# A bidirectional recurrence with tokens on partitions, and a head that loads the modulation weights in another order

**Profiler page.** One profiled execution on the slowest core, in us unless ns is written; L12 is line 12 of the kernel. 1 busy time (PEld: TensorE's weight loads), 2 busy tenths in 40 slices (PEclk: granted clock), 3 DMA queues, 4 the chain that ended last, 5 costly groups with the idle time before them and its releaser, 6 DMA issues.

```text
span 1336.3 us, 22359 instructions
## 1 busy us (share of the span) xinstructions
PE 1309.8 (98%) x8256; PEld 1105.9 (83%) x8256; DVE 583.3 (44%) x1105; ACT 684.6 (51%) x1056; POOL 707.5 (53%) x307
## 2 busy tenths in 40 slices
PE   5999999999999999999999999999999999999999
PEld 1688788777888888888777757999999987999999
DVE  3423686235444443400036465455532485556620
ACT  4561236344444444422137745666665667766652
POOL 0432002352544444454435211698899775798897
PEclk8999999999999999999999999999999999999999
DMA  9533733471333322353534351666666541566664
GB/s 358 189 95 95 265 130 142 157 273 58 111 98 101 99 94 94 126 204 98 170 137 142 95 205 52 230 196 194 191 202 209 177 139 61 192 198 193 189 206 126
DMA packets 60133, 210.19 MB, mean 157 GB/s; under 512 B 6432, under 2 KB 9760, under 8 KB 59936
## 3 DMA queue, kind: packets, MB, share of 16 engines
q1 hardware_dynamic: 59632, 207.52, 47.1%
q10 hardware_dynamic: 432, 1.70, 0.3%
HBM read 208.15 MB, written 1.05 MB: 157 GB/s over the span
## 4 chain that ended last, share of the span: by engine, by line
PE 94%; DVE 2%; ACT 1%; DMA 1%; SPq 1%; issue 1%; ACTq 0%; DVEq 0%
PE ps L351 74%; PE ps L478 2%; PE ps L1121 2%; PE ps L406 1%; PE ps L1115 1%; PE ps L1107 1%; PE ps L388 1%; PE ps L398 1%; PE ps L1478 1%; DMA raw<-wstream 1%; PE ps L1457 1%; SPq L313 1%; PE ps L1460 1%; PE ps L1101 1%; PE ps L1438 1%
## 5 line engine op out<-in xcount | busy, mean ns | idle before, releaser
L340 POOL TENSOR_TENSOR wlo<-raw,whi 128x1024 fp32r<-128x1024 f32 x291 | 695.2, 2406 | 613.6 <-ACT whi L335 612.8
L335 ACT ACTIVATE whi<-raw 128x1024 fp32r<-128x1024 f32 x291 | 306.5, 1056 | 214.2 <-PE ps L351 145.0
L351 PE MATMUL ps<-Hhi_,whi 128*128 128x256 f32 (+1 forms) x1336 | 388.6, 319 | 0.0
L351 PE MATMUL ps<-Hlo_,whi 128*128 128x256 f32 (+1 forms) x1336 | 384.6, 316 | 0.0
L351 PEld LDWEIGHTS ps<-Hhi_,whi 128*128 128x128 f32 x1336 | 250.9, 188 | 22.7 <-issue 4.6
L351 PEld LDWEIGHTS ps<-Hlo_,whi 128*128 128x128 f32 x1336 | 251.0, 188 | 19.9 <-issue 1.9
L351 PE MATMUL ps<-Hhi_,wlo 128*128 128x256 f32 (+1 forms) x1336 | 231.7, 316 | 0.0
L351 PEld LDWEIGHTS ps<-Hhi_,wlo 128*128 128x128 f32 x1336 | 194.4, 188 | 18.1
L351 PE MATMUL ps<-hidhi,whi 128*128 128x256 f32 (+1 forms) x528 | 151.1, 315 | 0.0
L351 PE MATMUL ps<-hidlo,whi 128*128 128x256 f32 (+1 forms) x528 | 150.7, 314 | 0.0
L774 ACT ACTIVATE u<-ps,par 128x256 f32<-128x256 f32 (+1 forms) x132 | 83.8, 635 | 114.5 <-PE ps L351 100.6
(11 more groups left out here) (331 smaller groups left out, 1605.1 us busy)
## 6 DMA issues: line engine op xcount, KB each, us to landing
raw<-wstream SPq DMA_DIRECT2D x367, 512.0 KB, 3.6
Haside_lo<-wstream SPq DMA_DIRECT2D x8, 512.0 KB, 5.7
Haside_hi<-wstream SPq DMA_DIRECT2D x8, 512.0 KB, 9.3
Paside<-wstream SPq DMA_DIRECT2D x4, 512.0 KB, 5.0
XT<-x_t SPq DMA_DIRECT2D x1, 1024.0 KB, 10.4
XT<-ctx_t SPq DMA_DIRECT2D x1, 1024.0 KB, 12.5
memx<-mem_t ACTq DMA_DIRECT2D x1, 1024.0 KB, 5.4
out_t<-XT SPq DMA_DIRECT2D x1, 640.0 KB, 6.2
```

The costliest lines, as they stand in the source:

```text
L335: nc.scalar.activation(whi[:, n % RING, :], raw[:, r % RAWS, :], ACT.Copy).then_inc(S["hi_ready"], 1)
L340: nc.gpsimd.tensor_tensor(wlo[:, r, :], raw[:, r, :], whi[:, n % RING, :].bitcast(F32), ALU.subtract).then_inc(S["lo_ready"], 1)
L351: mm = nc.tensor.matmul(o, a, b, start=start, stop=stop)
```

**Starting point.**

| what | value |
|---|---|
| time, median of 3 runs | 1339.4 us (1339.34 to 1344.83) |
| the profiled execution's own time; its span | 1338.25 us; 1336.3 us |
| TensorE busy in the span; TensorE in the chain that ended last | 98%; 94% |
| VectorE, ScalarE, GpSimd busy | 44%, 51%, 53% |
| first unit's products on TensorE; next, second unit's | from 7.70 us for 4.81 us; from 18.74 us |
| the norm's sum on TensorE | from 24.22 us for 1.13 us |
| granted clock, 10 to 20 us; 20 to 30 us; from 30 us | 0.73; 0.93; 1.00 |
| first tiles end; the gate's second product begins | 49.4 us; 50.77 us |
| recurrence, 8 passes | 139.6 to 219.3 us |
| one of its passes, 148.09 to 158.40 us in the chain of waits | 10.31 us |
| VectorE busy, 160 to 180 us | 17.16 us |

**Computes.**

```python
def ada_modulation(cond, w, b):
    m = jax.nn.silu(cond) @ w + b            # w: 1024 x 6144
    return jnp.split(m, 6, axis=-1)

def modulate(x, g, shift, scale):
    return rmsnorm(x, g) * (1 + scale[..., None, :]) + shift[..., None, :]
...
    q_dec = qc * jnp.exp(b)
    k_intra = kc * jnp.exp(-b)
    k_state = kc * jnp.exp(b_last - b)
    scores = jnp.where(mask, jnp.einsum('bnthd,bnshd->bnhts', q_dec, k_intra), 0.0)
    o_intra = jnp.einsum('bnhts,bnshv->bnthv', scores, vc)
    def step(S, xs):
        qd, ks, vv, bl = xs
        o = jnp.einsum('bthd,bhdv->bthv', qd, S)
        S = S * jnp.exp(bl)[..., None] + jnp.einsum('bthd,bthv->bhdv', ks, vv)
        return S, o
...
def gla_output(o, r, out_norm, w_out):
    B, L = o.shape[:2]
    o = rmsnorm(o, out_norm).reshape(B, L, GLA_HEADS * GLA_DV)
    return (o * jax.nn.silu(r)) @ w_out
```

**Change tried.** Head: units 0 and 2 are multiplied first (first batch), then the norm's first four chunks use them; units 1 and 3 are multiplied together after the fourth chunk's products of the first tiles. Unit 3 is loaded not into the ring but into the tile `gv`, which is free then. Ahead of the norm, and again ahead of the recurrence, ScalarE loads one table set that holds both the logarithm and the exponential.

Recurrence: the output has tokens on the partitions. Score products take the masked scores as the stationary side and 256 value columns as the moving one; state products take 64 tokens of the decayed query as the stationary side and the 256 columns of the state as the moving one. The sums of squares over 256 value channels come from ScalarE's accumulation, the inverse root scales the output as it is copied out (`stats`, `scaled`), and 32 transposes in eight groups of four (`out_turns`) bring the output back to channels on the partitions; before, sums came from VectorE's additions and eight matmuls with ones. Units 6 and 9, before at the start of the second pass and behind the fifth, now go between the score products and the state products of the second and the sixth pass.

```diff
@@ -64,7 +64,7 @@
     return [(n, n, 0, c) for n, c in STREAM if n in names]
-QUEUE = [unit(0, 0), unit(0, 1), unit(0, 2), ("gate", "gate", 0, 1), ("gq", "gq", 0, 1), unit(0, 3), ("gq_", "gq", 1, 3)] + whole("gk", "gv")
+QUEUE = [unit(0, 0), unit(0, 2), ("gate", "gate", 0, 1), ("gq", "gq", 0, 1), unit(0, 1), ("gq_", "gq", 1, 3)] + whole("gk", "gv")
 QUEUE += [unit(0, u) for u in range(4, 12)] + whole("gr") + [("gr_b", "gr_b", 0, 2), unit(1, 0), ("gr_c", "gr_b", 2, 2), unit(1, 1)] + whole("go")
@@ -86,18 +86,18 @@
     SRC += range(HOST[_host] + _first, HOST[_host] + _first + _count)
-ASIDE = [2, 3, 6, 7, 11]
-ASIDE_LOADED = {2: 128, 3: 128, 6: 256, 7: 256, 11: 320}
+ASIDE = [(0, 3), (1, 2), (1, 3), (1, 6), (1, 7), (1, 11)]
+ASIDE_LOADED = {(0, 3): 64, (1, 2): 192, (1, 3): 192, (1, 6): 320, (1, 7): 320, (1, 11): 384}
 ASIDE_SLOT = {}
 for _u in ASIDE:
-    _name, _host, _first, _count = unit(1, _u)
+    _name, _host, _first, _count = unit(*_u)
     ASIDE_SLOT[_u] = HOST[_host] + _first
 NRAW = len(SRC)
 assert sorted(SRC + [_s + _i for _s in ASIDE_SLOT.values() for _i in range(MOD_UNIT)]) == list(range(NSLOTS))
 TAKEN = list(range(NRAW))
-for _early, _unit in (("gate", "mod0_3"),):
+for _early, _unit in (("gate", "mod0_1"),):
     _before = range(RAW[_early], RAW[_unit])
...
@@ -314,17 +315,17 @@
         def load_aside(sp, u):
-            if u in (2, 3):
+            if u in ((1, 2), (1, 3)):
                 sp.wait_ge(S["slot_used"], used(START["go"] - 1))
-            elif u in (6, 7):
+            elif u in ((1, 6), (1, 7)):
                 sp.wait_ge(S["slot_used"], used(START["dn0"] - 1))
-            else:
+            elif u == (1, 11):
                 sp.wait_ge(S["a_o"], MH)
             for s in range(MOD_UNIT):
                 sp.dma_start(aside(u)[:, s, :], wstream[ASIDE_SLOT[u] + s]).then_inc(S["aside_in"], 16)
         def aside(u):
-            return {2: Haside_lo, 6: Haside_lo, 3: Haside_hi, 7: Haside_hi, 11: Paside}[u]
+            return {(0, 3): gv, (1, 2): Haside_lo, (1, 6): Haside_lo, (1, 3): Haside_hi, (1, 7): Haside_hi, (1, 11): Paside}[u]
         def hi_slot(act, n, i=0):
@@ -408,9 +409,9 @@
                     low_part(k - 1)
-                if k < 2 and norm == "mix0":
-                    mod_products(pe, 0, 3, (2 * k, 2 * k + 1))
-                if k == 2 and norm == "mix0":
+                if k == 3 and norm == "mix0":
+                    mod_products(pe, 0, 1)
+                    mod_products(pe, 0, 3)
                     mod_turn(pe, 1)
@@ -451,24 +452,24 @@
             nc.scalar.wait_ge(S["act_step"], counters["a"])
-        BATCHES = [(0, 0, 3), (0, 3, 4), (0, 4, 8), (0, 8, 12), (1, 0, 4), (1, 4, 8), (1, 8, 11), (1, 11, 12)]
+        BATCHES = [(0, (0, 2)), (0, (1, 3)), (0, (4, 5, 6, 7)), (0, (8, 9, 10, 11)), (1, (0, 1, 2, 3)), (1, (4, 5, 6, 7)), (1, (8, 9, 10)), (1, (11,))]
         MOD_BANK = {0: 2, 1: 3, 2: 7, 3: 7, 4: 7, 5: 2, 6: 7, 7: 7}
         def batch_of(layer, u):
-            return next(i for i, (L, a, b) in enumerate(BATCHES) if L == layer and a <= u < b)
+            return next(i for i, (L, units) in enumerate(BATCHES) if L == layer and u in units)
         def mod_products(pe, layer, u, slots=range(MOD_UNIT)):
             v, batch = u % 4, batch_of(layer, u)
-            first, last = u == BATCHES[batch][1], u == BATCHES[batch][2] - 1
+            first, last = u == BATCHES[batch][1][0], u == BATCHES[batch][1][-1]
             if first and batch in (3, 4, 7):
                 pe.wait_ge(S["mod_out"], batch)
             for s in slots:
-                if layer == 1 and u in ASIDE:
-
-                    pe.wait_ge(S["aside_in"], ASIDE_LOADED[u])
-                    rows, signal = aside(u)[:, s, :], S["aside_used"]
+                if (layer, u) in ASIDE:
+
+                    pe.wait_ge(S["aside_in"], ASIDE_LOADED[layer, u])
+                    rows, signal = aside((layer, u))[:, s, :], S["aside_used"]
                 else:
...
@@ -526,7 +529,6 @@
             mod_products(pe, 0, 0)
-            mod_products(pe, 0, 1)
             norm_pe(pe, "mix0", TT)
@@ -564,6 +566,7 @@
             act.wait_ge(S["xin"], 32)
+            nc.scalar.preload_act_table_set(LN_EXP)
             for m in range(KD):
...
@@ -1014,6 +1017,15 @@
         OBANK = (4, 6)
+        GR_BANK = (5, 4, 6)
+
+        def out_rows(tt):
+
+            return ps[:, OBANK[tt // 2], 256 * (tt % 2):256 * (tt % 2) + 256]
+
+        def out_tokens(h, tt):
+
+            return of[:, 2 * h + tt // 2, 256 * (tt % 2):256 * (tt % 2) + 256]
         def update(ch):
@@ -1084,7 +1096,7 @@
                 h, d = divmod(c, 2)
-                if c < 3:
+                if c in (0, 2):
                     mod_products(pe, 0, 5 + c)
@@ -1110,38 +1122,44 @@
                     pe.wait_ge(S["g_of"], h)
-                for vt in range(2):
-                    for tt in range(4):
-                        nc.tensor.matmul(ps[:, OBANK[vt], tt * P:(tt + 1) * P], gv[:, tt, h * 256 + vt * P:h * 256 + (vt + 1) * P],
-                                         am[:, d, tt * P:(tt + 1) * P], start=(d == 0 and tt == 0), stop=False, skip_group_check=True)
+                for tt in range(4):
+                    nc.tensor.matmul(out_rows(tt), am[:, d, tt * P:(tt + 1) * P], gv[:, tt, h * 256:(h + 1) * 256],
+                                     start=(d == 0 and tt % 2 == 0), stop=False, skip_group_check=True)
+                if c in (1, 5):
+                    mod_products(pe, 0, 5 + c if c == 1 else 4 + c)
                 for j in range(1, NCH):
                     ch = ORDER[d][j]
+                    p0 = CH * (ch % 2)
                     pe.wait_ge(S["g_S"], 7 * c + j)
-                    for vt in range(2):
-                        mm = nc.tensor.matmul(ps[:, OBANK[vt], ch * CH:(ch + 1) * CH], Sh[:, j, vt * P:(vt + 1) * P],
-                                              qdec[:, b, ch * CH:(ch + 1) * CH], start=False, stop=(d == 1 and j == NCH - 1), skip_group_check=True)
+                    mm = nc.tensor.matmul(out_rows(ch // 2)[p0:p0 + CH, :], qdec[:, b, ch * CH:(ch + 1) * CH], Sh[:, j, :],
+                                          start=False, stop=(d == 1 and j == NCH - 1), skip_group_check=True)
                 mm.then_inc(S["g_o"], 1)
                 if c == 2:
                     mod_turn(pe, 2)
-                elif 3 <= c < 7:
+                elif c in (3, 5, 6):
                     mod_products(pe, 0, 5 + c)
                 elif c == 7:
                     mod_turn(pe, 3)
-            def out_sums(h):
-
-                pe.wait_ge(S["g_vec"], h + 1)
-                nc.tensor.matmul(ps[:, h, :], ones, gq[:, h, :], start=True, stop=True).then_inc(S["g_oss"], 1)
-            for h in range(GH - 1):
-                out_sums(h)
-            pe.wait_ge(S["g_of"], GH)
+            def out_turns(m):
+
+                pe.wait_ge(S["g_of"], m // 2 + 1)
+                if m >= 4:
+                    pe.wait_ge(S["g_oc"], m - 3)
+                for tt in range(4):
+                    mm = nc.tensor.transpose(ps[:, m % 4, tt * P:(tt + 1) * P], out_tokens(m // 2, tt)[:, m % 2 * P:m % 2 * P + P], ident)
+                mm.then_inc(S["g_ot"], 1)
+            for m in range(4):
+                out_turns(m)
             for m in range(8):
                 n = START["gr"] + m
+                if m == 1:
+                    pe.wait_ge(S["g_of"], GH)
                 if m >= 3:
                     pe.wait_ge(S["g_y"], m - 2)
-                column_tile(pe, n, 4 + m % 3, xhi, xlo, TT)
-                if m == 0:
-                    out_sums(GH - 1)
+                if 2 <= m < 6:
+                    out_turns(m + 2)
+                column_tile(pe, n, GR_BANK[m % 3], xhi, xlo, TT)
                 if m == 5:
@@ -1188,6 +1206,22 @@
                 nc.scalar.activation(kst[:, :, :], ps[:, 0, :].rearrange("p (a b) -> p a b", b=P), ACT.Copy).then_inc(S["g_kst"], 1)
+            def stats(h):
+                act.wait_ge(S["g_o"], 2 * h + 2)
+                act.wait_ge(S["g_q"], 6 * (h + 1))
+                for tt in range(4):
+                    ins = nc.scalar.activation((gq, gk)[tt // 2][:, h, 256 * (tt % 2):256 * (tt % 2) + 256], out_rows(tt), ACT.Square,
+                                               accum_out=ostat[:, h, tt:tt + 1])
+                alink(ins)
+                alink(log_square(ostat[:, h, :], ostat[:, h, :], 256))
+                alink(inverse_root(ostat[:, h, :]))
+
+            def scaled(h):
+                for tt in range(4):
+                    ins = nc.scalar.activation(out_tokens(h, tt), out_rows(tt), ACT.Copy, scale=ostat[:, h, tt:tt + 1])
+                ins.then_inc(S["g_of"], 1)
+
+            nc.scalar.preload_act_table_set(LN_EXP)
             exps(0)
@@ -1195,32 +1229,34 @@
                 after(c)
+                if c % 2 == 0 and c >= 2:
+                    scaled(c // 2 - 1)
                 if c + 1 < 2 * GH:
                     exps(c + 1)
```

(70 more changed lines are left out.)

**Outcome.** The kernel now needs 0.77% more time.

| kernel | median | ratio to before, 95% interval |
|---|---|---|
| before | 1339.37 us (1339.13 to 1344.83) | |
| changed | 1350.56 us (1348.38 to 1351.83) | 1.0077 (1.0056 to 1.0098) |

The change makes the kernel 11.2 us slower. That is 0.8%, a small loss, but one outside the interval. The forecast was 1342 us with no change as the likeliest case; 1350.56 us lies in its range, near the top. Some executions of most of these kernels take about 5 us more than the rest (before: 1344.83 us beside 1339.13 to 1339.40 us), so a difference of medians of a few us is read together with the traces. The executions shown by the profiles took 1338.25 and 1351.83 us, with spans of 1336.3 and 1350.0 us.

A forecast was written before the change was run, and what follows sets the result against it. The prediction took TensorE to bound the kernel before, with most recurrence passes then bound by VectorE's loop; -8 + 1 + 5 + 4 = +2 us, and a little for a lower clock, gave 1342 us, range 1332 to 1353.

The forecast's parts named there:

- 8 us of gain: Recurrence: state products take less time and most passes become bound by VectorE's loop, 8 us saved over eight passes.
- 9 us of loss in the head: Head: about 5 us lost by both units after the fourth chunk, plus about 4 us of stall for the gate constants.
- the case in which the column halves do not overlap: Recurrence state products: unpaired halves keep about 3.1 us, giving 1350 us; slower had chance 0.3.
- The stall for the constants: Gate: constants queued behind slots 16 and 17 land 5 to 6 us after the first tiles, stalling TensorE about 4 us.
- a little: After the stalls: an unsized small addition to the +2 us sum for a lower clock.
- Both units in one lump after the fourth chunk: Head: both units hold the gain, so first to fifth chunk's scaling takes about 14 us, not 8.8; about 5 us lost.
- the 1.3 us: Start of the head: first chunk may start 1.3 us sooner, but TensorE idles at a low clock, so nothing counted gained.
- the 1.6 us expected: State products of a recurrence pass: alternating output halves overlap, so they take about 1.6 us.
- the loop through VectorE: Recurrence: states come from a 3.06 us VectorE chain, so most passes become bound by this loop at about 8.5 us.
- Behind the recurrence: End of the recurrence: 32 transposes replace eight sum matmuls, about 1 us more.

The follow-up runs named there:

- the extra products ahead of the norm: Whole change with gate constants issued first, plus unread TensorE multiplications, 24 before the squares and 4 after the turn of units 1 and 3: 1339.69 us.

**Why the forecast of no change came out 8.6 us too low.**

**The main cause.** The kernel became slower because the new order of the head costs far more than the recurrence gives back. With the head changed alone the kernel took 1357.75 us, 18.4 us more than before; with the recurrence changed alone it took 1334.26 us, 5.1 us less. The largest single part of the head's price is a place in a queue. SyncE issues all loads in one order, and the constants of the gate (a mask and the gate's second weights) stood behind weight slots 16 and 17. Before, those slots could be refilled as soon as early modulation units were multiplied; with one unit less in the ring, they wait until the first tiles are done. So the constants were issued at 59.36 us instead of 27.22 us, and TensorE waited 6.93 us. With only these three loads moved ahead of slot 16 the kernel took 1342.13 us instead of 1350.56 us.

**What held and what was luck.** The forecast had the signs right (a recurrence that gains, a head that loses) and both sizes wrong in the same direction: it put 8 us of gain against 9 us of loss in the head, and the traces show 4.9 against 17.7 us. That the time still lies in the range from 1332 to 1353 us is due to the width of the range. The forecast also named 1350 us, as the case in which the column halves do not overlap. The measured 1350.56 us is close to it by chance, for the halves do overlap.

**The stall for the constants.** The forecast saw this stall in the order of the loads and priced it at 4 us. The mechanism was right, the size was wrong: the wait itself added 5.8 us, since the two slots ahead and the constants together needed until 65.6 us to land, and behind it TensorE ran at 1.2 GHz. The eight products took 2.09 us instead of 1.14 us, and the stretch up to the recurrence was 2.8 us longer. With the constants first, that stretch was 88.83 us as before, and 8.4 us were gained in all. The forecast had put "a little" for this clock.

**Both units in one lump after the fourth chunk.** The forecast expected the fifth chunk's scaling 14 us after the first, instead of 8.8 us, and 5 us of loss. It was 13.6 us, so this step was right for that stretch: +4.9 us. Left out was what the 2.5 us of TensorE's idle time at the end of it does: the first tiles then ran partly at 1.2 GHz (0.77 from 50 to 60 us), another 2.0 us. In another execution with the same order, with the constants issued sooner, this part was 1.0 us. Spread over the first three chunks, with the constants first, the units left the clock at 1.00; the gate's products began 3.1 us sooner, and the kernel took 1338.51 us instead of 1342.13 us.

**The start of the head.** Loading one unit less and one table set less was counted as worth nothing, since the clock would eat the 1.3 us that they could give. In fact it was a loss of 2.2 us, of two parts. The table load, moved to just behind the wait for the tokens, delayed the squares: they began at 18.60 us instead of 17.44 us, though the tokens landed no later (1.2 us). And TensorE idled for 13 us before the norm's sum, with a granted clock of 0.50 from 20 to 30 us, so that the sum took 2.07 us instead of 1.13 us (0.9 us). Unit 2, which the order puts behind the sum, took 3.5 us at that clock, and 3.5 us before too, when it waited for its last slots: what the smaller load could give went into the clock, as the forecast had it. The Trainium skill, in "ScalarE: Activation LUTs", section "Table sets: the hidden batching unit", says that a logarithm and an exponential need one load where one set holds both; the trace agrees, with one load of 1.28 us where two had been. But both loads had been hidden before, the first (from 21.72 us) under VectorE's additions and the second (from 26.07 us) under unit 2's products, and the one that stayed moved to a place where it is not. With unit 2 multiplied while TensorE waited for the squares, and the table loaded before the tokens landed, the first chunk's scaling began at 29.31 us and the kernel took 1337.40 us instead of 1342.13 us.

**The recurrence.** The forecast was 8 us saved; the traces show 4.9 us (80.5 to 75.6 us), and the kernel with this part alone gained 5.1 us. The halves of 64 columns do overlap: fourteen records of 256 columns took 1.87 us, 0.13 us each, where their states were ready. This fits what the Trainium skill says in "TensorEngine Tiling (Array Packing)", section "When to Use Tiling": 64 stationary columns allow two tiles side by side. The step that was mis-sized is how much of that counts. Where no unit stood between score and state products they took 2.34 us (four passes of the chain of waits) against 3.07 us before, not the 1.6 us expected: they begin with some states ready, but the last product needs the last state. In one pass VectorE finished it at 192.62 us (189.56 + 3.06) and the products ended at 193.32 us. Only the two passes with a unit in between came to 1.87 us. The other part is the loop through VectorE. The forecast had it bind most passes at about 8.5 us; it bound two of eight, those without a unit, with 8.5 us from the start of the scores to that of the next. The same work without a unit had been 10.31 - 1.85 = 8.5 us of TensorE before, so these two passes gained nothing. Four passes that gained 0.7 us and two that gained 1.2 us make 5.3 us, near the 4.9 us measured. The passes with a unit behind them, bound by TensorE, came down from 10.3 us to between 9.5 and 9.6 us.

**Behind the recurrence.** Expected was 1 us more for 32 transposes in place of eight matmuls; it was 0.2 us. The 32 transposes took 1.80 us for the first sixteen and 0.44 us for each later group of four, 3.6 us in all, against 2.68 + 0.86 = 3.5 us for the eight matmuls with ones.

**The sum.** Forecast: -8 + 1 + 5 + 4 = +2 us. Traces: -4.9 + 0.2 + 17.7 + 0.7 = +13.7 us in the span, and +11.2 us in the medians. The head came out 8.7 us dearer than the forecast's 9 us. Of these, about 5.8 us are products at 1.2 GHz after idle times of 13, 2.5 and 7 us (0.9 us in the norm's sum, 2.0 us in the first tiles and 2.8 us behind the stall), 1.2 us are the table load in front of the squares, and 1.8 us are the longer wait for the constants. What remains open is why the extra products ahead of the norm did not keep the clock up in the execution profiled; they ended 2.2 us before the sum, and no run was made in which they ended later.

**What closes the account.** Taking off, one after another, what each edit gave (8.4 us for the constants' place, 3.6 us for the spread units, 4.7 us for unit 2 and the table load) leaves 1350.6 - 16.7 = 1333.9 us, which is next to the 1334.26 us of the kernel with the recurrence alone. In the traces the three edits let the recurrence begin 10.6, 3.1 and 2.7 us sooner, 16.4 of the 17.7 us that the head had lost. The three edits were not run together, so either sum is an inference.

**What to carry to other kernels.**

When a buffer or a queue gets a different order of entries, go through everything that one engine issues behind the moved entries, small constants too: they inherit the waits of what stands ahead of them. Price an idle time of TensorE as its length plus what the lower clock costs behind it; here the second part was half of the first behind the wait for the constants (2.8 us behind 5.8 us added), and 1.0 to 2.0 us behind an idle time of 2.5 us. When a unit of work is removed from a wait it had filled for nothing, look for other work to put in its place before the wait, as unit 2 here.

**What the runs showed of the hardware.**

- After 13.0 us of idle time the norm's sum (two records of 512 columns) took 2.07 us instead of 1.13 us, and even after 2.2 us, with the engine busy for 10 us before them, it took 1.98 us (granted clock 0.84 from 20 to 30 us). After 0.6 us of idle time it took 1.13 us.
- State products with 64 stationary columns and outputs in alternating halves of the partitions: 0.13 us for each record of 256 columns (14 in 1.87 us). Score products with 128 stationary columns and the same 256 columns: 0.24 us each (8 in 1.92 us).
- Products with tokens on the partitions made from half as many matmuls of twice the columns took the same time as before where nothing overlaps: 1.92 us for 8 records of 256 columns against 1.98 us for 16 of 128.
- In an execution that took 5.4 us longer than another, TensorE got through 88 instead of 91 products from 880 to 890 us at a granted clock of 1.00 in both. The two kernels are the same in that stretch.
